# A decoder layer with attention and experts: small loads later, sample values between the attention pairs, expert numbers read once a step

**Profile.** How to read it: one execution, slowest core, us unless ns; L and a number is a source line. 1 busy time by engine, 2 the same in 40 slices (tenths; PEclk the granted TensorE clock), 3 DMA queues, 4 the chain that set the end, 5 groups by cost and what they waited for, 6 DMA issues and landing times.

```text
span 1267.2 us, 18716 instructions
## 1 busy us (share of the span) xinstructions
PE 1133.8 (89%) x5505; PEld 450.5 (36%) x5505; DVE 511.1 (40%) x1178; ACT 185.3 (15%) x385; POOL 326.4 (26%) x320
## 2 busy tenths in 40 slices
PE   3899999998869998789999999999797988989965
PEld 1334444465423444233333333333232322323322
DVE  3103133045512546834444444344333434334457
ACT  2100100145500121011111111011100101011101
POOL 1100000000001001054445444444343443344400
PEclk9899999999888999899999999999998999899978
DMA  9965441199058000389999989897999989998495
GB/s 338 380 262 209 171 132 49 56 314 337 4 141 327 39 34 5 149 327 406 367 379 395 345 353 347 332 369 302 412 363 411 382 356 413 369 370 338 180 392 242
DMA packets 68412, 351.66 MB, mean 278 GB/s; under 512 B 14135, under 2 KB 14195, under 8 KB 34918
## 3 DMA queue, kind: packets, MB, share of 16 engines
q1 hardware_dynamic: 48766, 309.94, 63.9%
q0 software_dynamic: 18320, 37.07, 7.8%
q10 hardware_dynamic: 1240, 3.78, 0.8%
HBM read 336.03 MB, written 34.13 MB: 292 GB/s over the span
## 4 chain that ended last, share of the span: by engine, by line
PE 31%; DMA 13%; issue 5%; SPq 4%; DVE 3%; POOL 0%; ACT 0%; POOLq 0%; DVEq 0%
PE psum L1384 22%; DMA sb_stream<-w_exp_up 12%; PE psum L1410 8%; SPq L730 1%; DMA sb_stream<-expert_rows 1%; PE psum L1390 1%; SPq L1298 1%; SPq L1433 1%; DVE sb_work L2125 1%; DMA sb_work<-h_rows,sb_piece 1%; PE psum L1323 1%; DVE sb_work L2095 0%; DVE sb_x L2103 0%; PE psum L1339 0%; DVE sb_work L2102 0%
## 5 line engine op out<-in xcount | busy, mean ns | idle before, releaser
L1357 POOL DMA_INDIRECT sb_work<-h_rows,sb_piece x220 | 243.7, 1108 | 220.4 <-DVE sb_piece L1347 165.8
L1384 PE MATMUL psum<-sb_stream,sb_h2T 128*64 128x512 f32 x832 | 201.2, 627 | 32.4 <-DMA sb_stream<-w_exp_up 32.3
L1384 PE MATMUL psum<-sb_stream,sb_convg 128*64 128x512 f32 x832 | 189.3, 597 | 5.9 <-DMA sb_stream<-w_exp_up 4.0
L1410 PE MATMUL psum<-sb_stream,sb_hbuf 128*64 128x512 f32 x832 | 187.4, 592 | 0.0
L1520 POOL DMA_INDIRECT expert_rows<-sb_attn,sb_row x52 | 53.4, 1027 | 197.8 <-DVE sb_attn L1845 196.8
L1384 PEld LDWEIGHTS psum<-sb_stream,sb_h2T 128*64 128x64 f32 x832 | 57.2, 143 | 128.2 <-issue 127.7
L1410 PEld LDWEIGHTS psum<-sb_stream,sb_hbuf 128*64 128x64 f32 x832 | 59.6, 137 | 118.4 <-issue 118.3
L643 PE MATMUL psum<-sb_hT,sb_stream 128*128 128x512 f32 x192 | 87.2, 610 | 3.5 <-DMA sb_stream<-w_in 3.5
L1384 PEld LDWEIGHTS psum<-sb_stream,sb_convg 128*64 128x64 f32 x832 | 55.2, 137 | 97.5 <-issue 94.1
L707 PE MATMUL psum<-sb_stream,sb_hT 128*128 128x512 f32 x192 | 86.2, 606 | 0.0
L1585 ACT ACTIVATE sb_hbuf<-psum 128x256 f32<-128x256 f32 x53 | 20.4, 384 | 422.5 <-PE psum L1384 421.1
(11 more groups left out here) (332 smaller groups left out, 1097.2 us busy)
## 6 DMA issues: line engine op xcount, KB each, us to landing
sb_stream<-w_exp_gate SPq DMA_DIRECT2D x65, 1024.0 KB, 7.3
sb_stream<-w_exp_up SPq DMA_DIRECT2D x65, 1024.0 KB, 9.8
sb_stream<-w_exp_down SPq DMA_DIRECT2D x65, 1024.0 KB, 14.3
sb_stream<-w_ada SPq DMA_DIRECT2D x12, 2048.0 KB, 17.5
sb_stream<-expert_rows SPq DMA_DIRECT2D x7, 2048.0 KB, 20.2
sb_stream<-w_in SPq DMA_DIRECT2D x6, 2048.0 KB, 15.4
sb_stream<-cache_k SPq DMA_DIRECT2D x8, 1024.0 KB, 11.8
sb_stream<-cache_v SPq DMA_DIRECT2D x8, 1024.0 KB, 15.2
```

Source lines behind the costliest of these rows:

```text
L1357: pool.indirect_dma_start(xg[:, u, g * PD:(g + 1) * PD], None, h_pieces, bass.IndirectOffsetOnAxis(ap=piece[:, u, g:g + 1], axis=0), bound ...
L1384: last = pe.matmul(psum[lo:lo + LANE, 0, :].rearrange("p (a n) -> p a n", a=2), xT[c % 2][:, k, lo:lo + LANE], gu[j][:, k, :, :], start=(k ...
L1410: last = pe.matmul(psum[lo:lo + LANE, 4 + n, :], hidT[:, k, lo:lo + LANE], dn[j][:, k, n * 512:(n + 1) * 512], start=(k == 0), stop=(k == 1))
```

**Starting point.**

| what | value |
|---|---|
| time, median of 3 runs | 1267.62 us (1267.19 to 1273.59) |
| the profiled execution's own time | 1269.02 us |
| its span in the profile | 1267.2 us |
| TensorE matmul busy | 1133.8 us (89%) |
| VectorE, ScalarE, GpSimd busy | 511.1, 185.3, 326.4 us |
| moved by DMA | 351.66 MB, 278 GB/s in the mean |
| mean granted clock of TensorE | 0.952 of full speed |

**Computes.**

```python
hmix = rms_norm(x) * (1 + sc1) + sh1          # sc, sh, g: silu(c) @ w_ada + b_ada
q, k, v, hc, gb, gc = split(hmix @ w_in)      # w_in (1024, 3072)
q, k = rotary(q), rotary(k)                   # 8 heads of 64
# attention over (window, dilation) = (128, 1), (512, 4), (2048, 16):
for w, d in BRANCHES:                         # prompt: own keys; sample: cache_k / cache_v + own keys
    s = q . k[rows] * scale ; p = exp(s - max) ; o = p @ v / sum(p)
attn  = combine branches by softmax(logsumexp)
yconv = gb * conv3(gc * hc)                   # conv_w, state_conv
x = x + g1 * (concat(rms_norm(attn, g_attn_out), rms_norm(yconv, g_conv_out)) @ w_out)
hff = rms_norm(x) * (1 + sc2) + sh2
e = top 8 of 64 experts (groups first)        # router
x = x + g2 * (sum_e gate_e * (silu(hff @ Wg[e]) * (hff @ Wu[e])) @ Wd[e] + shared expert)
y = rms_norm(x, g_final)
```

**Modification.** Three things change. The small loads of stage one are issued when the first block of `w_in` is in, not when the fourth slab is. In stage two the turned probabilities of a pair are copied two steps behind its scores instead of one; the sample group's probabilities are turned during the key units (first half) and at pair 1 (second half), and the value products are cut into nine chunks for each half that stand between the pairs. For that the scores use three PSUM banks in turn instead of four, and a fourth bank holds the values. In stage three SyncE reads the expert and the flag of each lane of a block once and keeps them in registers, where it read them again for the down weights; the reads of a block stand together, ahead of its loads, and two blocks are read at the head of each round.

```diff
-                pool.wait_ge(slab_in[0], 2 * 16)
+                pool.wait_ge(w_in[0], 16)
...
             # stage two, ScalarE
                 for e in range(2 * UNITS):
                     take_keys(e)
                     if e == UNITS + 1:
                         exponent(0)
+                    if e == UNITS + 4:
+                        act.wait_ge(stored, 4 * 16)
+                        take_turned(0)
                 exponent(1)
-                for n in range(N + 2):
+                for n in range(N + 3):
                     if n < N:
                         exponents(n)
-                    if 0 <= n - 1 < N:
-                        take_first_head(n - 1)
+                    if n == 1:
+                        take_turned(1)
+                    if 0 <= n - 2 < N:
+                        take_first_head(n - 2)
...
             # stage two, TensorE
                 def scores(n):
-                    if n >= 2:
-                        pe.wait_ge(sc_read, 2 * (n - 1))
                     for h in range(2):
-                        lo = h * HD
-                        pe.matmul(psum[:, 2 * (n % 2) + h, 0:(i + 1) * P], ...
+                        lo, m = h * HD, 2 * n + h
+                        if m >= 3:
+                            pe.wait_ge(sc_read, m - 2)
+                        pe.matmul(psum[:, m % 3, 0:(i + 1) * P], ...
...
+                def turn_probs(g):       # transposes of sp_of[g] into banks 4 and 5
+                def turn_new(g):
+                def values(g, t):
+                    if t == 0:
+                        pe.wait_ge(spt_a, g + 1)
+                        if g:
+                            pe.wait_ge(om_ok, g)
+                    if t == 4:
+                        pe.wait_ge(spt_v, 2 * g + 1)
+                    if t == 8:
+                        pe.wait_ge(spt_v, 2 * g + 2)
+                    k = SPARSE if 4 <= t < 8 else P
+                    rows_ = arrived(pe, "v", g, t // 4) if t < 8 else None
+                    for b in range(4):
+                        lo = 32 * b
+                        rhs = rows_[b][0:k, t % 4, :] if t < 8 else v_sb[:, NPT, :]
+                        last = pe.matmul(psum[lo:lo + 32, VALUES, :], spT_of[g][0:k, t, lo:lo + 32], rhs,
+                                         start=(t == 0), stop=(t == 8))
+                    if t in (3, 7, 8):
+                        last.then_inc(spv, 1)
...
+                    if e == UNITS + 3:
+                        turn_probs(0)
+                    if e == UNITS + 4:
+                        turn_new(0)
+                chunks = {t: [(0, t)] for t in range(9)}
+                chunks |= {10: [(1, 0)], 11: [(1, 1)], 12: [(1, 2), (1, 3)], 13: [(1, 4), (1, 5)],
+                           14: [(1, 6)], 15: [(1, 7)], 16: [(1, 8)]}
                 for n in range(N + 4):
                     if n < N:
                         scores(n)
+                    if n == 1:
+                        turn_probs(1)
+                    for g, t in chunks.get(n, ()):
+                        values(g, t)
+                    if n == 1:
+                        turn_new(1)
                     if n % NPT == 2 and n > NPT:
                         pair_values(n // NPT - 1)
+                    if n == N + 2:       # fold of both halves
...
             # stage three, SyncE
-                def gate_up_weights(i, c):
+                def gate_up_weights(i, c, lanes):
-                    for j in range(LANES):
-                        e, new = expert_of(sp, b, j), is_new(b, j)
+                    for j, (e, new) in enumerate(lanes):
                         with sp.If(new > 0):
...                                       # down_weights in the same way
-                    for h in range(3):
+                    def trip(h, even, odd):
                         with sp.If(nb > 3 * i + h):
-                            gate_up_weights(i, 2 * h + 1)
+                            gate_up_weights(i, 2 * h + 1, odd)
                             sp.wait_ge(s["go"], 3)
-                            down_weights(i, 2 * h)
+                            down_weights(i, 2 * h, even)
+                            following = what(i, 2 * h + 2)
                             with sp.If(nb > 3 * i + h + 1):
-                                gate_up_weights(i, 2 * h + 2)
-                            down_weights(i, 2 * h + 1)
+                                gate_up_weights(i, 2 * h + 2, following)
+                            then = what(i, 2 * h + 3) if h < 2 else None
+                            down_weights(i, 2 * h + 1, odd)
+                            if h < 2:
+                                trip(h + 1, following, then)
+
+                    trip(0, what(i, 0), what(i, 1))
```

More of the change, by code:

```diff
@@ L756, in stage_2 @@
         square = tmp("square", [P, SEQ])
-        spare = pT[:, :, :, :].rearrange("p h t n -> p (h t n)")
         sp0 = tmp("s_probs", [P, SK])
-        sp_of = (sp0[:, :], k_sb[:, :, :].rearrange("p t n -> p (t n)")[:, 0:SK])
-        spT_of = [spare[:, 9 * P * g:9 * P * (g + 1)].rearrange("p (t n) -> p t n", t=9) for g in range(2)]
-        s_out = spare[0:NS, 18 * P + SK:18 * P + SK + W]
+        old_k = k_sb[:, :, :].rearrange("p t n -> p (t n)")
+        sp_of = (sp0[:, :], old_k[:, 0:SK])
+        spT_of = [x.rearrange("p (t n) -> p t n", t=9) for x in (old_k[:, SK:SK + 9 * P], masks[:, A_SN:A_SN + 9 * P])]
+        s_out = sp0[0:NS, 0:W]
+        s_square = old_k[0:NS, 0:W]
         snm = tmp("s_nm", [P, 2, 4])
         sden = tmp("s_den", [P, 2, 2])
-        om = probs[:, 0, :, :]
+        om = qz[:, :, :, :].rearrange("p c b n -> p (c b n)").rearrange("p (g n) -> p g n", g=2)
+        VALUES = 3
         early = [pT[:, n, :, :] for n in range(2)]
@@ L807, in _ @@
                         else:
-                            sp.wait_ge(spv, 2 * g + half + 1)
+                            sp.wait_ge(spv, 3 * g + half + 1)
                     load_phase(sp, j)
@@ L819, in _ @@
                 pool.wait_ge(stored, 4 * 16)
-                pool.wait_ge(pv, WC)
-                for g in range(2):
-                    pool.memset(spT_of[g][:, 8, :], 0.0).then_inc(zeroed, 1)
+                pool.wait_ge(new_ps, 2)
+                pool.wait_ge(turn_ps, 2 * WC)
+                pool.memset(spT_of[0][:, 8, :], 0.0).then_inc(zeroed, 1)
             @block.scalar
@@ L870, in exponent, with take_turned @@
                                    accum_out=sden[:, g, 0:1]).then_inc(sp_ok, 1)
+                def take_turned(g):
+                    act.wait_ge(spt_ps, 3 * g + 1)
+                    act.copy(spT_of[g][:, 0:4, :], psum[:, 4, :].rearrange("p (t n) -> p t n", t=4)).then_inc(spt_a, 1)
                 for e in range(2 * UNITS):
@@ L875, in _ @@
                         exponent(0)
+                    if e == UNITS + 4:
+                        act.wait_ge(stored, 4 * 16)
+                        take_turned(0)
                 exponent(1)
-                for n in range(N + 2):
+                for n in range(N + 3):
                     if n < N:
                         exponents(n)
-                    if 0 <= n - 1 < N:
-                        take_first_head(n - 1)
-                    if n % NPT == 1 and n > NPT:
+                    if n == 1:
+                        take_turned(1)
+                    if 0 <= n - 2 < N:
+                        take_first_head(n - 2)
+                    if n % NPT == 2 and n > NPT:
                         keep_pair(n // NPT - 1)
-                for g in range(2):
-                    act.wait_ge(spt_ps, g + 1)
-                    act.copy(spT_of[g][:, 0:4, :], psum[:, 3 * g, :].rearrange("p (t n) -> p t n", t=4)).then_inc(spt_a, 1)
                 act.wait_ge(out_ps, 1)
@@ L920, in read_pair @@
                         v.wait_ge(sc, 2 * n + h + 1)
-                        v.tensor_tensor_reduce(probs[:, n % 3, h, 0:w], psum[:, 2 * (n % 2) + h, 0:w], masks[:, A_PN + a:A_PN + 512],
+                        v.tensor_tensor_reduce(probs[:, n % 3, h, 0:w], psum[:, (2 * n + h) % 3, 0:w], masks[:, A_PN + a:A_PN + 512],
                                                -HD ** -0.5, 3e38, ALU.add, ALU.min, nmax[:, h, n:n + 1]).then_inc(sc_read, 1)
@@ L979, in read_scores, with take_sparse, take_new, take_values @@
                     v.tensor_tensor(snm[:, g, 2:3], snm[:, g, 0:1], snm[:, g, 1:2], ALU.min).then_inc(ssc_read, 1)
+                def take_sparse(g):
+                    v.wait_ge(spt_ps, 3 * g + 2)
+                    v.tensor_copy(spT_of[g][0:SPARSE, 4:8, :], psum[0:SPARSE, 5, :].rearrange("p (t n) -> p t n", t=4)).then_inc(spt_v, 1)
+                def take_new(g):
+                    v.wait_ge(spt_ps, 3 * g + 3)
+                    v.tensor_copy(spT_of[g][0:NS, 8, :], psum[0:NS, 4, 0:P]).then_inc(spt_v, 1)
+                def take_values(g):
+                    v.wait_ge(spv, 3 * (g + 1))
```

(114 more changed lines are left out.)

**Predicted.** TensorE was taken to pace the kernel nearly everywhere the change acts, with three kinds of waiting removed beside its work. The sum was 1267.6 - 25 - 1.5 - 5 = 1236 us, range 1224 to 1247.

**Effect.** Faster: a run takes 1.6% less time than it did.

The changed kernel takes 1247.03 us in the median of four runs (1245.90 to 1249.07) against 1267.40 of the kernel before: a ratio of 0.984, with an interval from 0.9807 to 0.9872. It is 20 us faster, where 31.5 were forecast, and the median lies 0.03 us outside the range, at its upper end.

The account below looks back on a forecast made before the run.

Parts of the forecast that it names:

- the three terms: Attention value products moved between pairs, minus 25 us; later small loads in the first stage, minus 1.5; expert-stage reads, minus 5.
- The term's own parts: Second stage: 16.4 us of chunks plus some 3 of turns, a third to a half absorbed, some 3 us of tail.
- 3 us of tail: Behind the sixteen attention pairs: some 3 us were to remain of the 36.7 us before the third stage's first product.
- The step on the gaps: Between attention pairs: a third to a half of the moved work falls into gaps where TensorE waits for ScalarE or VectorE.
- the third term: Expert stage: 1.84 us of reading between two lanes' loads goes, but transfers are bandwidth bound; minus 5 us.
- the strongest way to a slower kernel: Expert round heads: reading two blocks falls after weight slots' release, 9 x 5 = 45 us lost, 1287 us; slower: chance 0.02.
- The small loads: First stage: starting them later may give back 1 to 2 us of the first w_in product's 3.49 us wait; minus 1.5.

**Why the prediction was wrong.**

The forecast was 1236 us, and the kernel took 1247.0. The direction was right, and the main cause of the gain too; one of the three terms had the wrong sign. Two errors cancelled in part: the largest gain was 6 us better than forecast, and the term with the wrong sign 19 us worse.

**The main cause of the gain is the second stage,** where the sample group's value products moved from behind the sixteen attention pairs to places between them. With this part alone the kernel took 1236.9 us against 1268.3. From the first pair's scores to the third stage 91.5 us became 63.0. The forecast was 25 us here, and the trace gives 28.5, or 30.7 with what lies ahead of it. The term's own parts, a half to two thirds of 19.4 us of moved work and 3 us of tail, leave 12.7 to 15.9 us and not the 12 that it used, so they give 21 to 24. The step on the gaps was right: it held that a third to a half of the moved work would fall into idle time between the pairs, and this idle time fell by 7.45 us (9.95 to 2.50), 38% of the 19.4. What it left out is the clock of the pairs themselves. The granted clock went from 0.87 between the pairs and 0.82 in the tail to 1.00, and most of the 11.8 us by which TensorE's busy time fell from 71.1 us is that. This is read from the traces; no run separates the clock from the gaps, or the chunks from the later copies and the three banks that came with them. 4 chunks took 3.64 us in the tail at full clock, and 2 took 1.92 between pairs, about the same. The Trainium skill, "TensorE: Matmul & The Clock Gate", section "What's actually happening", says that the throttled clock is the default state and that activity releases the throttle. This case's trace agrees: with the gaps filled the stretch ran at the upper of the two levels, 2.4 GHz, throughout.

**The step that failed is the third term, minus 5 us for the experts' reads.** It measured plus 14.2: with all reads put back and the rest as changed the kernel took 1232.8 us instead of 1247.0. The prediction counted the reads that vanish between a block's two lanes (1.84 us from one issue to the next, now 0.50) and put the reads moved ahead at nothing in its sum. The experts run in blocks of two lanes, six blocks to a round of a hardware loop, and SyncE loads a block's weights when the block two back has released their slot. Reading once meant that a round begins with eight reads in a row, before the loads for its second block are issued. At the head of most rounds there was nothing to hide them in: SyncE needs 5.0 to 5.6 us to get from the end of the loop back to its head, and of the eight second blocks behind the first round, five had their first load 1.8 to 4.3 us behind the release of the slot in the kernel before. At the second round it was issued 0.28 us after the release, with the last read ended 0.1 us ahead of it, so SyncE was only just in time. With eight reads where two had stood it was issued 4.9 us late there, in which the DMA engines were busy for 0.17 of the time instead of 0.84, and TensorE waited 5.12 us instead of 0.27. With only the first trip of each round reading lane by lane again, the kernel took 1230.1 us, 17 under the changed one, and the load went out 0.2 us after the release. The size of the loss is less settled than its cause: the once-only reads alone, in the kernel before, made it slower by 7.0 us (1275.3 against 1268.3), where the traces show 15.5 us lost around the second blocks of the rounds, against 18.3 in the changed kernel (35.4 us beyond the unhindered blocks with all reads at the head, 17.1 with all put back).

The prediction did name this as the strongest way to a slower kernel, 5 us late at each of nine rounds, and priced it at 45 us. The cost was 17.9 us in the profile. The load did come 3.9 to 5.7 us behind the release at seven of the eight heads, but half of that had been there already: summed over the eight, the lateness went from 17.7 to 34.7 us, 2.1 a round and not 5. At two heads one lane alone loads, and there 4.4 and 5.2 us of lateness brought no wait; at one head SyncE is in time even with eight reads; at two it had been 4.1 and 4.3 us late before, with waits of 6.3 and 6.5 us that are 5.8 and 4.2 after. The waits grew at the other three, by 13.0 us together. What was wrong was to give it almost no chance when no row had been read that showed slack at the head of a round, and to leave even a part of it out of the sum.

**The small loads** were priced at minus 1.5 us. The first `w_in` product waits 3.08 us instead of 3.49, and with the loads back at their old place and the second stage alone changed it waits 2.82. By the traces about a microsecond may be there; the times of the kernels with and without this part (1232.8 and 1236.9 us) overlap in their runs, so it stays open.

With the second stage at its measured 31.4 us, the reads at plus 14.2 and the small loads left at 1.5, the sum gives 1248.9 us against 1247.0; with the reads at zero it gives 1234.7, against the 1232.8 that was measured without them.

**What to carry to other kernels.**

A queue that issues loads in order has slack at some places and none at others: before moving scalar work ahead of an issue, read at each such place how long after the release the issue comes. A gap of about 0.2 us says that the queue stood waiting, but not for how long, so read when its last instruction ahead of the wait ended. A longer gap says that it was late, and whatever is put ahead of the issue comes on top. Look at the seams of a loop by themselves, since a mean over all blocks hides them. And work that stands in a tail behind a pipelined loop can be cut into chunks the size of the loop's gaps: here it filled idle time, its loads were asked for earlier, and the clock stayed up.

**What the runs showed of the hardware.**

- A read of a table value into a register of SyncE is not cheap. Two reads between two issues made 1.84 us of what is 0.50 without them, 0.67 us a read, and eight reads in a row stand 0.65 us apart (580.1 to 584.0 for six of these steps). They don't overlap. The Trainium skill, "DMA: Bandwidth & Descriptors", section "Latency and other measured facts", gives a floor of about 600 ns for a `tensor_load`. The steps of this trace lie near it, while the record of the load itself lasts 0.27 us.
- Going back to the head of a hardware loop took SyncE 5.0 to 5.6 us in the eight rounds before and 5.6 to 6.2 after, from the branch to its next instruction (573.5 to 579.3 us in the rows above). What goes on in this time no row tells.
- A wait of 5 us costs more than itself: the 8 matmul records behind block 7's wait took 3.45 us at a granted clock of 0.55, and 3.68 at 0.50 in the kernel with the reads alone, instead of the 1.94 of a row at full clock. In the profile after, positions 0 and 1 lost 17.9 us, of which the waits in front of the second blocks make 10.2 (25.1 against 14.9).
- The same kernel's runs differ by up to 11 us within one session (1260.68 to 1271.29 before). Terms of 1 to 3 us can't be read from medians of four runs here; the traces had to carry them.
